# Weaving a depthwise convolution into the spatial-gating and gate stages, with part of a layer norm on GpSimd

### What is the reference?

```python
xn = rms_norm_2(h, norm1_g[i])
proj = jnp.einsum('bsd,dk->bsk', xn, w_in[i])
(sg_u, sg_v, g_q, g_k, g_v, g_r, g_a, a_q, a_k, a_v, c_a, c_g) = jnp.split(proj, cuts, axis=-1)
y_a = spatial_gating(jax.nn.gelu(sg_u), jax.nn.gelu(sg_v), sg_ln_g[i], sg_ln_b[i], sg_w[i], sg_b[i])
...
y_d = conformer_conv(c_a, c_g, conv_dw_w[i], conv_dw_b[i], conv_ln_g[i], conv_ln_b[i])
for n, y in enumerate((y_a, y_b, y_c, y_d)):
    gate = jax.nn.sigmoid(jnp.einsum('bsd,de->bse', xn, w_gate[i, n]) + b_gate[i, n])
    merged = merged + gate * jnp.einsum('bsk,kd->bsd', y, w_branch[i, n])

def spatial_gating(u, v, ln_g, ln_b, w_s, b_s):
    v = layer_norm(v, ln_g, ln_b)
    ...
    mixed = jnp.einsum('gij,bnjgc->bnigc', w, vb) + b_s.T[None, None, :, :, None]
    return u * mixed.reshape(bsz, s, SG_WIDTH)

def conformer_conv(a, g, dw_w, dw_b, ln_g, ln_b):   # 31 taps, 512 channels
    y = a * jax.nn.sigmoid(g)
    y = lax.conv_general_dilated(y, dw_w[:, None, :], ...) + dw_b
    return jax.nn.silu(layer_norm(y, ln_g, ln_b))
```

### What was edited?

The convolution is run beside the whole of `conv_proj`, `sv`, the norms of `sv` with `su`, the spatial gating and `merge(0)`: one convolution step after each of their steps (`weave(..., 1, 1)`), with any steps that are left also before mark "4". Before, it ran one step beside each step of `conv_proj`, `sv`, the later part of `merge(0)`, `av` and `gv`. The preparation of the spatial weights (`next(sp_)`) moves from before the norms to behind `su`. The last two operations of the norm of `sv`, times `sg_ln_g` and plus `sg_ln_b` (4 tiles of 128 x 512 each), move from VectorE to GpSimd, and TensorE waits for GpSimd's result. `att_zero` now comes behind `av` instead of behind `aq`.

```diff
--- before.py
+++ after.py
@@ -814,12 +814,14 @@
                 if lag:
                     yield from self.linear(f"wb{n}3", self.ev_wb(n, lag))
 
-            def gated(self, sp_, conv):
-                first = self.merge(0)
+            def gated(self):
+                first, sp_ = self.merge(0), self.spatial()
+                next(sp_, None)
+                yield
                 next(first)
                 yield
                 yield from sp_
-                yield from paced(first, conv)
+                yield from first
 
             def mark(self, label):
                 SG.mark(label)
@@ -881,18 +883,14 @@
             f.mark("h3")
             f.spill2()
             f.conv_start()
-            conv, sp_ = f.conv(), f.spatial()
-            run(paced(chain(f.conv_proj(), f.linear_tok("sv", f.ev_sv)), conv))
-            next(sp_, None)
-            run(both(f.sv_norms(), f.linear("su", f.ev_su)))
-            run(f.gated(sp_, conv))
+            weave(chain(f.conv_proj(), f.linear_tok("sv", f.ev_sv),
+                        both(f.sv_norms(), f.linear("su", f.ev_su)), f.gated()), f.conv(), 1, 1)
             f.mark("4")
             f.att_start()
-            run(paced(f.linear_tok("av", f.ev_av), conv))
-            run(paced(f.linear_tok("gv", f.ev_gv), conv))
-            run(paced(f.linear("aq", f.ev_aq), conv))
-            run(conv)
+            run(f.linear_tok("av", f.ev_av))
             f.att_zero()
+            run(f.linear_tok("gv", f.ev_gv))
+            run(f.linear("aq", f.ev_aq))
             run(f.linear("ak", f.ev_ak))
             weave(f.att_pairs(), chain(f.linear("ga", f.ev_ga), f.linear("gk", f.ev_gk), f.linear("gq", f.ev_gq),
                                        f.linear("gr", f.ev_gr), f.merge(3)), 32, 21)
@@ -1504,7 +1502,7 @@
                     pe.wait_ge(*PA.free("sm", g))
                     pe.wait_ge(*at("sp_ve", "w"))
                     for b in range(4):
-                        pe.wait_ge(*at("sv_ve", "b", b))
+                        pe.wait_ge(*at("sv_po", "b", b))
                         t = mm(bk[:, b * P:(b + 1) * P], A[:, 25 + b, g * P:(g + 1) * P], A[:, 30, g * P:(g + 1) * P], True, True)
                     t.then_inc(*inc("sp_mm", g))
                     PA.put(("sm", g), "sp_ve", "b", g)
@@ -2827,11 +2825,6 @@
                     v = A[:, 25 + b, :]
                     ve.wait_ge(*at("bn_act", "ri", b))
                     ts(ve, v, v, BN[b][:, 8:9], BN[b][:, 10:11], ALU.subtract, ALU.mult).then_inc(*inc("sv_ve", b))
-                    ve.wait_ge(*at("sv_ve", b))
-                    ve.wait_ge(SG.sem("sg_in"), 64)
-                    tt(ve, v, v, A[:, 31, :], ALU.mult).then_inc(*inc("sv_ve"))
-                    ve.wait_ge(*last("sv_ve"))
-                    tt(ve, v, v, A[:, 32, :], ALU.add).then_inc(*inc("sv_ve", "b", b))
                     if b % 2:
                         yield
 
@@ -3204,8 +3197,15 @@
 
             def sv_norms(self):
                 yield
-                yield
-                yield
+                for b in range(4):
+                    v = A[:, 25 + b, :]
+                    po.wait_ge(SG.sem("sg_in"), 64)
+                    po.wait_ge(*at("sv_ve", b))
+                    tt(po, v, v, A[:, 31, :], ALU.mult).then_inc(*inc("sv_po"))
+                    po.wait_ge(*last("sv_po"))
+                    tt(po, v, v, A[:, 32, :], ALU.add).then_inc(*inc("sv_po", "b", b))
+                    if b % 2:
+                        yield
 
             def spatial(self):
                 yield
```

### Where does the old version spend its time?

How to read it: one execution, slowest core, us unless ns; L and a number is a source line. 1 busy time by engine, 2 the same in 40 slices (tenths; PEclk the granted TensorE clock), 3 DMA queues, 4 the chain that set the end, 5 groups by cost and what they waited for, 6 DMA issues and landing times.

```text
span 2454.1 us, 26811 instructions
## 1 busy us (share of the span) xinstructions
PE 2328.1 (95%) x10936; PEld 1865.9 (76%) x10936; DVE 1091.1 (44%) x1600; ACT 934.7 (38%) x1354; POOL 674.6 (27%) x399
## 2 busy tenths in 40 slices
PE   7889899999999999999999899989989999999996
PEld 3677888986676787788888788778767787888875
DVE  2566665455643433433321589723453343332233
ACT  2654443225424333433322332244552343332234
POOL 1141144100310244222222312221232353332333
PEclk9999999999999999999999999999999999999998
DMA  8232222121322133433333432232212322333331
GB/s 273 69 95 61 78 70 85 53 69 52 82 56 56 53 104 93 129 94 103 95 95 97 127 100 88 78 86 86 76 54 69 120 87 85 112 95 95 103 121 52
DMA packets 347983, 220.64 MB, mean 90 GB/s; under 512 B 18394, under 2 KB 327245, under 8 KB 347861
## 3 DMA queue, kind: packets, MB, share of 16 engines
q1 hardware_dynamic: 338462, 202.31, 28.3%
q10 hardware_dynamic: 9398, 16.62, 2.0%
HBM read 210.49 MB, written 8.41 MB: 89 GB/s over the span
## 4 chain that ended last, share of the span: by engine, by line
PE 79%; DVE 7%; ACT 6%; POOL 3%; issue 2%; DMA 2%; ACTq 0%; SPq 0%; DVEq 0%; POOLq 0%
PE ps L341 78%; ACT arena L359 2%; DVE arena L370 2%; DVE arena L362 2%; ACT whi L359 1%; DMA wraw<-in_w_in_dram 1%; ACT scr L359 1%; POOL wlo L362 1%; PE ps L344 1%; DVE scr L370 1%; POOL arena L362 1%; ACT L350 1%; ACT L359 1%; DVE arena L367 0%; DVE wlo L362 0%
## 5 line engine op out<-in xcount | busy, mean ns | idle before, releaser
L362 POOL TENSOR_TENSOR wlo<-wraw,whi 128x1024 fp32r<-128x1024 f32 (+1 forms) x163 | 390.3, 2395 | 1150.8 <-ACT whi L359 1150.8
L341 PE MATMUL ps<-hhi,whi 128*128 128x512 f32 x1664 | 449.1, 410 | 31.4 <-ACT whi L359 23.4
L359 ACT ACTIVATE whi<-wraw 128x1024 fp32r<-128x1024 f32 (+1 forms) x328 | 340.9, 1041 | 358.7 <-PE ps L341 286.6
L341 PE MATMUL ps<-hhi,wlo 128*128 128x512 f32 x1664 | 420.6, 391 | 1.6 <-POOL wlo L362 1.6
L341 PE MATMUL ps<-hlo,whi 128*128 128x512 f32 x1664 | 420.7, 392 | 1.3 <-POOL hlo L362 1.2
L341 PEld LDWEIGHTS ps<-hhi,whi 128*128 128x128 f32 x1664 | 315.3, 194 | 115.2 <-issue 40.0
L341 PE MATMUL ps<-arena 128*128 128x128 f32 (+6 forms) x2304 | 339.3, 301 | 33.2 <-ACT arena L359 24.6
L341 PEld LDWEIGHTS ps<-hlo,whi 128*128 128x128 f32 x1664 | 315.4, 190 | 69.4 <-POOL hlo L362 2.1
L362 DVE TENSOR_TENSOR wlo<-wraw,whi 128x1024 fp32r<-128x1024 f32 (+2 forms) x165 | 215.5, 1306 | 340.3 <-ACT whi L359 340.0
L341 PEld LDWEIGHTS ps<-hhi,wlo 128*128 128x128 f32 x1664 | 314.2, 189 | 68.6 <-POOL wlo L362 3.0
L341 PEld LDWEIGHTS ps<-arena 128*128 128x128 f32 (+1 forms) x2304 | 288.0, 198 | 64.8 <-issue 24.3
(11 more groups left out here) (192 smaller groups left out, 2503.7 us busy)
## 6 DMA issues: line engine op xcount, KB each, us to landing
wraw<-in_w_in_dram SPq DMA_DIRECT2D x99, 512.0 KB, 3.9
wraw<-in_w_ff_dram SPq DMA_DIRECT2D x64, 512.0 KB, 4.0
wraw<-in_ffn_w_up_dram SPq DMA_DIRECT2D x44, 512.0 KB, 3.8
wraw<-in_w_ada_dram SPq DMA_DIRECT2D x32, 512.0 KB, 3.9
wraw<-in_w_gate_dram SPq DMA_DIRECT2D x32, 512.0 KB, 3.6
arena<-in_w_ada_dram SPq DMA_DIRECT2D x8, 1024.0 KB, 11.6
wraw<-in_ffn_w_down_dram SPq DMA_DIRECT2D x16, 512.0 KB, 3.7
wraw<-in_w_branch_dram SPq DMA_DIRECT2D x16, 512.0 KB, 3.4
```

What stands on the lines that cost most here:

```text
L341: return pe.e.matmul(o, l, r, start=start, stop=stop)
L359: return ac.e.activation(o, i, f, bias=bias, scale=scale, **kw)
L362: return q.e.tensor_tensor(o, a, b, op)
```

### What were the times without the change?

| | before |
|---|---|
| median of 3 runs (lowest to highest) | 2455.95 us (2455.6 to 2456.81) |
| the profiled execution, its span | 2455.95 us, 2454.1 us |
| granted TensorE clock, mean | 0.979 |
| busy: PE, DVE, ACT, POOL | 95%, 44%, 38%, 27% |
| chain that ended last: PE, DVE, ACT, POOL | 79%, 7%, 6%, 3% |

### What happened to the run time?

The edit cost 1.0% of the run time.

| | before | after |
|---|---|---|
| median (lowest to highest) | 2456.38 us (2455.6 to 2460.26) | 2484.31 us (2481.43 to 2486.16) |
| ratio, 95% interval | | 1.0100 (1.0085 to 1.0115) |
| profiled execution, its span | 2455.95 us, 2454.1 us | 2485.41 us, 2483.5 us |
| from the store of the residual behind the first block (`xs2`) to its reload | 1379.7 to 1922.8: 543.1 us | 1384.6 to 1952.2: 567.6 us |

The kernel became slower by 1.0%, 21 to 28 us. The median is that of four executions; all fourteen on record lie between 2476.03 and 2486.3 us, with a median of 2482.13 us. The last row is read from the issue times of two transfers that enclose all that was changed: this stretch grew by 24.5 us.

The account below looks back on a forecast made before the run. TensorE was taken to set the pace, with VectorE nearly as full (busy 38.87 of 40 us). A 15 us stall before the branch product less 6 us at the tail gave +9 us: 2465 us, range 2448 to 2478.

Parts of the forecast that it names:

- VectorE ends the spatial part about 22 us later: At the end of the spatial gating: VectorE's added work, less relief and idle time, delays it by about 22 us.
- 28.0 us for nine steps: Between token projection and first branch product: nine convolution steps where none ran, at 3.11 us per four taps, on VectorE.
- 9.2 us for which GpSimd's eight norm operations hold VectorE: In the sv norm: eight operations, 11.0 us on GpSimd, disturb VectorE by a share of 2.08/2.48, some 9.2 us.
- the 5.7 us that these took on VectorE: In the sv norm: VectorE loses eight tensor_tensors of 0.71 us each, a relief of 5.7 us.
- the 9.5 us that it had idle: Around the spatial gating: VectorE was idle 9.5 us (40 - 30.53), taken as room for the added steps.
- 15 us of the 22 reach TensorE: Before the branch product: one gate unit of slack and partly overlapping waits leave TensorE an estimated stall of 15 us.
- The early tail wins back 6 us: At the convolution's end, moved into the gate stage: wins about 6 us of the 6.7 us that TensorE falls behind.
- The later steps fit beside the gates: After the spatial gating: the remaining convolution steps fit beside the gates, with no term in the sum.

### Why the direction was right and the size was not

The forecast was 2465 us, 9 us more than before; measured were 2484.31 us.

The main cause: the new schedule moves nine steps of the convolution, 39 of its taps on VectorE, from beside the later projections `av` and `gv` to before the end of the gate stage, where VectorE is busy 39 us in 40 and had only 9.5 us free around the spatial gating. TensorE waits for what VectorE cannot do in time. With the old schedule put back into the changed kernel, the norm still on GpSimd and the transposes still late, it took 2459.74 us (ratio to the kernel before 1.0005, interval 0.9996 to 1.0015) against 2484.31 us; with 37 of the 39 taps left out, 2454.7 us; with the nine steps run later in the same stage, two beside each gate step, 2483.23 us.

Point by point:

- *VectorE ends the spatial part about 22 us later.* About right. The last low part of the spatial result was started 101.2 us behind the store of the residual before (1480.91) and 125.9 us after (1510.50): 24.7 us later.
- *That is 28.0 us for nine steps and 9.2 us for which GpSimd's eight norm operations hold VectorE, less the 5.7 us that these took on VectorE and the 9.5 us that it had idle.* The mechanism was right; that the sum came out nearly right is luck, as its errors cancel. Nine steps are 39 taps and not 36, but only eight of them, 35 taps or 34 x 0.78 + 0.54 = 27.1 us, come before the last spatial operation. What runs on GpSimd disturbs them: with the norm on VectorE the eight took 30.2 us, with it on GpSimd 36.8 us; with the scalings (4.0 us for four that take 2.1 alone) and one weight split (2.29 instead of 1.22 us) that is 6.6 + 1.9 + 1.1 = 9.6 us. The norm operations themselves took 7.8 us when they were put back on VectorE, so the move costs VectorE 9.6 - 7.8 = 1.8 us; in that run the whole kernel took 2478.69 us, 5.6 us less, and the stretch from the residual's store to its reload was 2.8 us shorter. The idle time was the term furthest off: from the statistics of the `sv` norm to the last spatial operation (1448.94 to 1480.17 before, 1453.19 to 1509.75 after) VectorE's busy time rose from 22.08 to 50.56 us, but its idle time fell only from 9.15 to 6.00 us. VectorE still has to wait there, for the first weights (3.33 us) and for ScalarE's part of the spatial results (0.70 us each time). As to the company of GpSimd, four taps took 6.88 us instead of 3.11 us beside its norm. The Trainium skill, "SBUF — State Buffer", section "Who interferes with whom", says that a VectorE instruction with two SBUF inputs contends with a GpSimd instruction that reads SBUF; the trace agrees.
- *15 us of the 22 reach TensorE, because it has a gate unit of slack.* (A gate unit is the 24 products with one unit of gate weights.) This step failed. Everything arrived: the stretch grew by 24.5 us. The gate unit between the spatial product and the branch product was there before as well, and TensorE still waited 0.43 and 0.17 us for the spatial result (lines below); the slack was already used up. Besides, TensorE stood 10.18 us in front of the spatial product itself, ahead of that unit. With only the spatial transposes put back ahead of the norms this wait went, and the waits for the branch product's input grew from 7.5 to 20.4 us, the longest 11.97 us: 2483.64 us.
- *The early tail wins back 6 us, nearly all that TensorE loses at the end of the convolution (148 matmuls in 40 us instead of 178, 6.7 us).* This step failed too. In those 40 us TensorE was busy for 37.48, so only 2.5 us of the loss were waiting. Most of the rest is the statistics products of the convolution's norm, which are slower than the others and move along: eight of them held TensorE for 3.5 us before (1584.56 to 1588.06) and 3.3 us after (1568.75 to 1572.04), where eight at its pace of 178 in 40 us take 1.8 us. In the 60 us around the tail TensorE started 226 matmuls after (1540 to 1600) and 148 + 75 = 223 before (1560 to 1620), against 267 at that pace: the hole was moved and shrank by 3 matmuls, 0.7 us. TensorE waited 2.61 us for the last tap, 2.03 us before. Even with VectorE relieved of the 37 taps the early tail gained only 2.9 us by the stretch, 5.0 us by the medians.
- *The later steps fit beside the gates.* Right as scheduled: one step beside each gate step cost no wait of note but the 2.61 us for the last tap. There is no second one to be had: two each made TensorE wait 9.9 us for weight splits and 14.96 us for the last tap.

TensorE in the kernel before, at the branch product and at the tail of the convolution:

```profile
1480.89 1.20 PE L341 MATMUL ps<-ya,whi 128*128 128x512 f32 x4 [0.43 <-ACT ya L359]
1482.26 0.50 PE L341 MATMUL ps<-ya,whi 128*128 128x512 f32 x1 [0.17 <-POOL ya L362]
...
1578.10 1.12 PE L341 MATMUL ps<-arena,cst 128*128 128x512 f32 x2 [2.03 <-DVE arena L370]
...
1584.56 4.06 PE L341 MATMUL ps<-arena,cst 128*128 128x512 f32 x8
1588.06 2.39 PE L341 MATMUL ps<-hhi,whi 128*128 128x512 f32 x8
```

Put together with the measured sizes: 24.7 us at the branch product less 0.7 us at the tail is 24.0 us, where the forecast had 15 - 6 = 9 us; the stretch grew by 24.5 us and the ratio's interval is 21 to 28 us. The waits of TensorE listed in this stage grew by less, from 11.6 to 32.4 us; a part of the rest is the clock, below.

What stays open: how many of the nine steps VectorE's idle time could have taken for nothing. No run had fewer than nine and more than none.

### What carries over to other kernels?

Before work is pulled forward on an engine that is not the bottleneck, read its busy time in the very stage that receives it: VectorE is 44% busy over the span and 97% busy beside the gates, and some 30 us of taps moved there from beside `av` and `gv` cost 24.5 us, and much the same in another order. Not all of its idle time there can be used either: of 9.15 us, 6.00 us stayed. Slack of the bottleneck engine counts only if its present wait shows it: where it already waits a few tenths of a microsecond at the same place, a delay passes through in full. A stretch in which that engine does less than its pace is not all waiting: at the tail 2.5 of 6.7 us were, and most of the rest was slower work, which a new schedule only moves. The longest wait in a trace need not be the cause: taking away a wait of 10.18 us put one of 11.97 us behind it.

### What did the runs show of the hardware?

When VectorE and GpSimd both ran operations with two SBUF inputs, they finished them one for one, four each in some 6.9 us: a tap of 128 x 512 in float32 took 6.88/4 = 1.72 us instead of 3.11/4 = 0.78 us, and GpSimd's operation 6.56/4 = 1.64 us instead of 5.50/4 = 1.37 us. VectorE lost 0.94 us for each of GpSimd's, more than the 0.71 us (1.42 us for two) that it would have needed for the operation itself, so a full VectorE gained nothing by handing this work over; with the work back on VectorE the stretch was 2.8 us shorter.

Behind a long wait TensorE's granted clock, whose two levels are 1.2 and 2.4 GHz, was lower for a while. Behind the 10.18 us wait the 32 matmuls of the spatial product took 5.66 us at a mean clock of 0.66 of the higher level (1490.3 to 1496), and 3.73 us in the runs in which TensorE came to them without a wait. Behind waits of 3 us it went either way: eight matmuls took 3.48 us behind 2.96 us in the changed kernel (clock 0.54), and 2.11 us behind 2.99 us in the kernel with the transposes put first (clock 1.00).
